# Where the four tiles under a convolution norm's mean and variance are added up

## The diff under test

VectorE adds the four tiles in two instructions: tiles 0 and 1 plus tiles 2 and 3 (one instruction over two tiles), then the two results. TensorE multiplies the ones with the one tile that is left. This is done once for the mean, with the result put in `lsq` before the squares are, and once for the squares, in place. The semaphore `conv_done` now comes from the second add and not from the last tap, and the new `lsq_summed` replaces `lsq_ready` as what TensorE waits for.

```diff
                         if h * QT + t == MEAN_AT:
-                            column_sums(f"lnm{l}", ones, [cacc[:, m, c0:NT] for m in range(CK)], [[conv_done]] + [[]] * 3)
+                            column_sums(f"lnm{l}", ones, [lsq[:, 0, c0:NT]], [[conv_done]])
                         if h * QT + t == VARIANCE_AT:
-                            column_sums(f"lnv{l}", ones, [lsq[:, m, c0:NT] for m in range(CK)], [[lsq_ready]] * CK)
+                            column_sums(f"lnv{l}", ones, [lsq[:, 0, c0:NT]], [[lsq_summed]])
...
             def conv_norm(l, c0):

                 w = NT - c0
+                own(tap_step[CK - 1])
+                both = step(v.tensor_tensor(lsq[:, 0:2, c0:NT], cacc[:, 0:2, c0:NT], cacc[:, 2:4, c0:NT], ALU.add))
+                own(both)
+                v.tensor_tensor(lsq[:, 0, c0:NT], lsq[:, 0, c0:NT], lsq[:, 1, c0:NT], ALU.add).then_inc(conv_done, 1)
                 u = plan.units[f"lnm{l}"][0]
                 full_bank(u)
                 for m in range(CK):
                     x = cacc[:, m, c0:NT]
                     v.scalar_tensor_tensor(x, bank[u.bank][:, 0:w], -1.0 / CONV, x, ALU.mult, ALU.add).then_inc(lnx_ready, 1)
                 v.tensor_copy(mark, one).then_inc(bank_free[u.bank], 1)
+                dve.wait_ge(lsq_ready, V.next(lsq_ready, CK))
+                own(step(v.tensor_tensor(lsq[:, 0:2, c0:NT], lsq[:, 0:2, c0:NT], lsq[:, 2:4, c0:NT], ALU.add)))
+                v.tensor_tensor(lsq[:, 0, c0:NT], lsq[:, 0, c0:NT], lsq[:, 1, c0:NT], ALU.add).then_inc(lsq_summed, 1)
                 dve.wait_ge(lnr_ready, V.next(lnr_ready))
...
-                            if k < TAPS - 1 or m < CK - 1:
-                                tap_step[m] = step(ins)
-                            else:
-                                ins.then_inc(conv_done, 1)
+                            tap_step[m] = step(ins)
```

More of the change, by code:

```diff
@@ L744, in build @@
             "isums_made", "isums_used", "conv_gated", "osig_ready", "aq_copied"))
-        branch_gated, res0_ready = sem("branch_gated"), sem("res0_ready")
+        branch_gated, res0_ready, lsq_summed = sem("branch_gated"), sem("res0_ready"), sem("lsq_summed")
         last_sq, gates1_ready, gates2_ready = sem("last_sq"), sem("gates1_ready"), sem("gates2_ready")
```

## The computation

```python
def layernorm(x, w, b):
    xf = x.astype(jnp.float32)
    xc = xf - jnp.mean(xf, axis=-1, keepdims=True)
    y = xc * lax.rsqrt(jnp.mean(xc * xc, axis=-1, keepdims=True) + EPS)
    return (y * w.astype(jnp.float32) + b.astype(jnp.float32)).astype(x.dtype)

def conformer_conv(u, dw_w, dw_b, ln_w, ln_b, w_o):
    a, g = jnp.split(u, 2, axis=-1)
    h = dwconv(a * jax.nn.sigmoid(g), dw_w, dw_b)      # 31 taps
    return jax.nn.silu(layernorm(h, ln_w, ln_b)) @ w_o
```

## Where the time went without the edit

| | before |
|---|---|
| median of three runs | 3531.24 us (3530.91 to 3531.88) |
| the profiled execution's own time | 3530.89 us |
| its span in the trace | 3529.1 us |
| PE (TensorE matmul) busy | 3383.2 us, 96% |
| DVE (VectorE) busy | 2051.9 us, 58% |
| ACT (ScalarE) busy | 662.5 us, 19% |
| granted TensorE clock, mean | 0.983 of full |
| chain that ended last | PE 90%, DVE 6%, ACT 2%, DMA 1%, issue 1% |

### Profiler output for the unedited kernel

One profiled execution on the slowest core, in us unless ns is written; L12 is line 12 of the kernel. 1 busy time (PEld: TensorE's weight loads), 2 busy tenths in 40 slices (PEclk: granted clock), 3 DMA queues, 4 the chain that ended last, 5 costly groups with the idle time before them and its releaser, 6 DMA issues.

```text
span 3529.1 us, 51831 instructions
## 1 busy us (share of the span) xinstructions
PE 3383.2 (96%) x21526; PEld 2966.3 (84%) x21526; DVE 2051.9 (58%) x4167; ACT 662.5 (19%) x1561; POOL 182.8 (5%) x140
## 2 busy tenths in 40 slices
PE   8999989998999989989999999999999999999998
PEld 5878645787888878868999999987899899987898
DVE  3587553464653167564897675534575766434574
ACT  2101342012221021242121111023111111033111
POOL 0000000003453300000000000000000000000000
PEclk9999999999999999999999999999999999999999
DMA  5244001222223335403445444432344444432443
GB/s 228 78 167 167 24 25 60 91 89 72 84 89 127 131 102 196 174 25 139 149 168 168 150 168 139 154 131 94 133 168 166 140 168 139 154 120 99 139 169 120
DMA packets 65609, 450.19 MB, mean 128 GB/s; under 512 B 7136, under 2 KB 10336, under 8 KB 13792
## 3 DMA queue, kind: packets, MB, share of 16 engines
q1 hardware_dynamic: 65376, 446.88, 36.6%
HBM read 445.80 MB, written 1.05 MB: 127 GB/s over the span
## 4 chain that ended last, share of the span: by engine, by line
PE 90%; DVE 6%; ACT 2%; DMA 1%; issue 1%; SPq 0%; DVEq 0%; ACTq 0%
PE bank L1174 61%; PE bank L908 14%; PE bank L1344 3%; PE bank L1426 2%; PE bank L958 2%; DVE conv_sum L2417 1%; PE bank L1028 1%; PE bank L976 1%; PE bank L1053 1%; PE bank L1468 1%; PE bank L1107 1%; PE bank L1129 1%; DMA weight_ring<-w_q 1%; PE bank L1118 0%; DVE region_b L2156 0%
## 5 line engine op out<-in xcount | busy, mean ns | idle before, releaser
L1174 PE MATMUL bank<-normed,weight_ring 128*128 128x128 f32 (+1 forms) x5472 | 765.4, 296 | 20.6 <-DVE normed L2778 9.9
L1174 PEld LDWEIGHTS bank<-normed,weight_ring 128*128 128x128 f32 x5472 | 709.6, 193 | 70.0 <-issue 36.5
L1174 PE MATMUL bank<-normed,mixer_small 128*128 128x128 f32 (+1 forms) x3040 | 385.1, 281 | 3.6 <-DVE normed L2799 3.6
L1174 PEld LDWEIGHTS bank<-normed,mixer_small 128*128 128x128 f32 x3040 | 364.4, 192 | 9.4 <-issue 4.6
L908 PE MATMUL bank<-normed,weight_ring 128*128 128x256 f32 (+1 forms) x1088 | 295.7, 422 | 0.9 <-DVE region_o L2219 0.6
L1174 PE MATMUL bank<-region_a,weight_ring 128*128 128x128 f32 (+1 forms) x2128 | 294.5, 293 | 0.6 <-DVE region_a L2372 0.6
L1174 PEld LDWEIGHTS bank<-region_a,weight_ring 128*128 128x128 f32 x2128 | 272.1, 192 | 16.7 <-issue 7.1
L908 PEld LDWEIGHTS bank<-normed,weight_ring 128*128 128x128 f32 x1088 | 200.5, 190 | 76.6 <-issue 55.2
L1174 PE MATMUL bank<-turned,weight_ring 128*128 128x256 f32 (+1 forms) x944 | 199.0, 353 | 0.0
L1174 PEld LDWEIGHTS bank<-turned,weight_ring 128*128 128x128 f32 x944 | 163.6, 190 | 18.4
L1174 PE MATMUL bank<-region_a,mixer_small 128*128 128x128 f32 (+1 forms) x1232 | 160.5, 282 | 0.0
(11 more groups left out here) (310 smaller groups left out, 4689.8 us busy)
## 6 DMA issues: line engine op xcount, KB each, us to landing
weight_ring<-w_ada SPq DMA_DIRECT2D x48, 1024.0 KB, 6.3
weight_ring<-w_up SPq DMA_DIRECT2D x44, 1024.0 KB, 4.8
weight_ring<-w_f1up SPq DMA_DIRECT2D x44, 1024.0 KB, 4.8
weight_ring<-w_f2up SPq DMA_DIRECT2D x44, 1024.0 KB, 4.8
weight_ring<-w_gt SPq DMA_DIRECT2D x32, 1024.0 KB, 4.8
weight_ring<-w_qk SPq DMA_DIRECT2D x24, 1024.0 KB, 4.9
weight_ring<-w_v SPq DMA_DIRECT2D x20, 1024.0 KB, 4.9
weight_ring<-w_pj SPq DMA_DIRECT2D x16, 1024.0 KB, 4.8
```

Of the source, the lines that this page charges most:

```text
L1174: mm = nc.tensor.matmul(bank[u.bank][:, pair.columns(p)], lhs(k), rhs(k), start=begins and p in pair.opens and k == 0, stop=ends and p in ...
```

## Forecast, written ahead of the run

The prediction took TensorE to bound the kernel where the sums stand: 3531.2 us less 5.1 (layer 0) and 2.6 (layer 1), together 7.7, with adds free, is 3523.5. It predicted 3523.6 us, 8 times in 10 between 3521.6 and 3526.2.

## Measured

About level: a run takes 0.28% less time than it did.

| | before | after |
|---|---|---|
| median, 11 runs each | 3531.24 us (3526.87 to 3534.94) | 3521.52 us (3518.68 to 3524.90) |
| ratio after to before | | 0.9972, 95% interval 0.9965 to 0.9980 |
| the profiled execution's own time | 3530.89 us | 3524.90 us |
| its span in the trace | 3529.1 us | 3523.1 us |
| PE busy, records | 3383.2 us, 21526 | 3377.0 us, 21502 |

The kernel became faster by 9.7 us between the medians; by the ratio, 7.1 to 12.4 us. TensorE has 24 records fewer, VectorE 8 more. The execution that was profiled after the change is the slowest of its eleven, so the spans differ by only 6.0 us.

A forecast was written before the change was run, and what follows sets the result against it.

The forecast's parts named there:

- What bounds the kernel: Around the sums, TensorE sets the pace without idle time, 90% of the last-ending chain being its own work; VectorE, ScalarE ahead.
- What the products are worth: Six of eight records fewer per sum: 5.1 us saved in layer 0, 2.6 us in layer 1, together 7.7 us.
- What the adds cost: Four VectorE adds a layer, off the path; a pair in layer 0 costs about 2.0 us with the wait between.
- about 2 us to spare at the variance: Layer 0 variance: adds end at about 349.9 us, TensorE arrives at 352.0; layer 1 holds too.
- Whether it reaches the end: Everything behind the sums follows TensorE, weight transfers included, so the 7.7 us saving reaches the end almost whole.
- a mean clock low enough for 3541 us: Whole kernel: TensorE's mean granted clock 0.978 instead of 0.983 adds about 17 us; slower by over 0.2% had chance 0.02.
- a part of the gain lost in a later wait: Behind the sums, a later wait ends by something else, leaving a gain below 0.2% (7.1 us); within 0.2% had chance 0.40.
- the lower edge: Whole kernel time: 3521.6 us, the fast end of the range expected 8 times in 10.
- the term for all the rest of the kernel: Outside the sums, no change of time was counted: 3531.2 less 7.7 us gave 3523.5 us.
- the chance of 0.58 for clearly faster: Whole kernel: chance 0.58 of being faster by over 0.2% (7.1 us).

## Looking back

### Why the prediction was right and where it was wrong

**What bounds the kernel.** The prediction said that TensorE sets the pace where the sums stand, with VectorE and ScalarE ahead. In the trace it is busy without a break from the mean's sum to the end of the value projection, before (37.95 us) and after (32.79 us). That was right.

**What the products are worth.** It put what six of a sum's eight records hold TensorE for at 2.57 us in layer 0 and 1.30 in layer 1, 7.7 us for four sums. The stretches that hold them became shorter by 5.16 and 2.59 us, 7.75 in all. This is the main cause of the measured gain: a kernel with those products removed and no add in their place lost the same 7.75 us there and ran at 0.9977 of the time before, and one that made every product of the sums five times, 32 records more in each, grew by 41.3 us there and by 40.3 us at the end. A 128x512 f32 product took 0.85 us. The Trainium skill (FP8 and Floating Point Precision, TensorE Precision Notes) says that true FP32 takes four passes through the array, and its page TensorE: Matmul & The Clock Gate (Wait — 56ns, not 53.3ns?) has 215.7 ns from the start of one matmul of 512 columns to the start of the next, back to back at 2.4 GHz; an estimate from the two is 4 x 0.2157 = 0.86 us, and the trace agrees to about 0.01 us.

**What the adds cost.** It put a pair at about 2.0 us with the wait between, off the path, with about 2 us to spare at the variance. The adds took 1.23 and 0.69 us, 1.95 from start to end, and TensorE came 2.27 us after the last one. With all adds made and no product removed the kernel took 3531.19 us, 1.0001 of before (0.9992 to 1.0009), and the stretches with the sums kept their length to 0.01 us: they were free there, as predicted. The Trainium skill (VectorE: DVE Perf Modes, The TRN2 errata) gives an f32 tensor_tensor add over N elements as (N+151)/0.96 ns; an estimate by it is 0.691 us for N = 512 and 1.224 us for N = 1024, and the trace agrees (0.69 and 1.23).

**Whether it reaches the end.** It expected almost all to arrive. The dose of 41.3 us arrived as 40.3 (35.3 to 45.2), so a microsecond there is worth about one at the end (0.86 to 1.10). That was right. What it feared did not come: neither a mean clock low enough for 3541 us (the eleven executions had 0.981 to 0.984), nor a part of the gain lost in a later wait that these runs can tell from nothing. The clock was also priced at twice what it costs here, 17 us for 0.005. Take the 71 executions that have a granted clock on record (25 of before, 20 of the change, 26 of the kernels built from them), with 7.75 us added back or 41.28 taken off where products were removed or added: eight at 0.980 average 3534.8 us and seven at 0.984 average 3528.2, about 1.7 us for 0.001.

**The expected size and the range.** This is the step that failed: 7.7 us of saving, 3523.6 us, with 3521.6 as the lower edge. The measured medians lie 9.7 us apart (by the ratio 7.1 to 12.4), and 3521.52 is just below that edge. The products were not mis-sized: 7.75 us went where they stood. What was mis-sized is the term for all the rest of the kernel, which the sum put at nothing, and to which the range gave 2 us on the faster side without a reason. The 9.7 us less 7.75 leave about 2 us there.

The rest of the kernel is not that steady. For the same changed program it took 3458.4 us in one profiled execution and 3450.0 in another, with the changed stretches equal to 0.01 us, and 3456.6 us in that of the kernel before; the mean granted clocks were 0.982, 0.985 and 0.983. The prediction had only three runs of before at hand, within 1.0 us. Twenty-five runs of that kernel spread over 10.1 us (3526.66 to 3536.75), and eleven of the changed one over 6.2. The medians of the kernel before in two sets, of 11 and of 25 runs, were 3531.24 and 3533.22 us, so a median can move by the 2 us that were missing with no change at all. That this is what happened is not shown. In the second set the changed kernel had 3522.87 us, 8.8 us less by the ratio (0.9975, 0.9965 to 0.9985); both sets lie beyond 7.75 us, and the intervals of both hold it. On which side of the edge the median fell, by 0.1 us, was luck; a lower edge some 2 us further down would have allowed for the scatter. The scatter goes with the clock, as the 71 executions show.

With a gain this near to 0.2% of the time (7.1 us), the chance of 0.58 for clearly faster also hung on this scatter, and not on the mechanism.

### What to carry to other kernels

Where TensorE is the pace and a sum over partitions takes several tiles, adding the tiles on an engine with slack was worth TensorE's start-to-start time of the products removed (7.75 us here, 7.7 by the count ahead of time), with adds that ended before TensorE asked. Check the tightest of these margins (2.27 us here); what adds cost that end too late, no run here shows. Count it from when one sum starts to when the next product does, not from busy time, which was 3.60 us for a sum that held the engine 3.43. And for changes of a few microseconds in thousands, compare the stretch that holds the change between two traces: here, with TensorE never waiting in it and its clock at 1.00, it repeats to 0.01 us, where whole executions of one program differ by 10. Then show with a larger dose that the stretch reaches the end.

### What the runs showed of the hardware

The granted clock scatters between executions of one program, and the time scatters with it. In six profiled executions (the kernel before, the changed one twice, and the kernels with the adds alone, with one tile and no adds, and with the products five times) the work outside the change took 3450.0 us at a mean clock of 0.985 and 3464.9 us at 0.979, with the four others in order between.

Within a trace the lower level of 1.2 GHz goes with waits of TensorE. With all six traces cut into slices of 5 us, 240 slices have a mean clock under 0.95. In 237 of them, or in the slice just ahead, TensorE was not busy for over 0.5 us, and the other three come just after such slices. A wait alone does not bring it: the same holds for 432 of the 3985 slices at 0.99 and above. An early stretch, cut at the same products, had 0.85 and took 23.25 us in two executions, and had 0.79 and took 24.09 us in two others, while from the mean's sum to the end of the value projection, where TensorE never waits, the clock was 1.00 in all six. The Trainium skill (TensorE: Matmul & The Clock Gate, What's actually happening) states that the point after a kernel's start at which the clock changes varies from run to run; in the early stretch of these traces it varied too (0.85 and 0.79).

That the scatter of the clock is the cause of the time's scatter is read from the order of the six and from the 71 executions above; no run here held the clock fixed.
